# A hybrid decoder block on one core: ranking block by block, first row dots in retention, one convolution term on ScalarE

## The edit

Ranking goes token block by token block (t outer, head inner) and makes the row indices of a block right behind its heads; the pieces of this work are counted in units and put between the mixers' instructions (`rank_some`, `units`). Fetches of the first block begin at tile 14 of pass two, in the middle of retention, in a ring of 4 buffers, then 6, then 8. Their dots read the tokens from a copy in SBUF until PSUM is free of retention. The softmax of the three blocks moves to the start of stage A. Of the short convolution the copy of the two carried columns and the first term (scale and bias) move from VectorE to ScalarE, in both passes. The numbers of dots due come out of the constants as follows.

| dots done by | before | after |
|---|---|---|
| tile 40 of pass two | 3 | 55 |
| tile 64 | 85 | 125 |
| end of pass two (104) | 207 | 240 |
| 216 | 515 | 539 |
| end of stage A (`A_DOTS`) | 541 | 565 |
| left for stage B, of 896 | 355 | 331 |

```diff
 def rate(tile):
-    if tile < PICKED_AT or <last two tiles of M2 and O, first two of A>:
+    if tile < 14 or <the same>:
         return 0
+    if tile < 24:
+        return (10, 20, 30, 15, 28, 0, 15, 30, 30, 15)[tile - 14]
     if tile < 2 * S1:
-        return 34
+        return 15 if tile < 26 else 24 if tile < 2 * C_PAIR else 29 if tile < 2 * M2_PAIR else 32
     if tile >= SHIFT_ROWS:
         return 20
-    return 28
+    return 27 if tile < 2 * S1 + LEAD + SPAN * (ND - 1) else 28
+def units(tile):
+    if tile < 2 * M1_PAIR + 2:
+        return 0
+    return 6 if tile < 2 * C_PAIR else 1 if tile < 2 * M2_PAIR else 5 if tile < 2 * O_PAIR else 3

+RING_1 = (0, 1, 6, 7)
+RING_2 = (0, 1, 2, 3, 6, 7)
 def asked(tile):
-    return min(due(tile), due(tile - 3) + 3) if tile > SHIFT_ROWS else due(tile)
+    if tile > SHIFT_ROWS:
+        return min(due(tile), due(tile - 3) + 3)
+    if tile <= RANKED[1]:
+        return min(due(tile), due(tile - 2) + len(RING_1))
+    return min(due(tile), due(tile - 2) + len(RING_2)) if tile <= RANKED[2] else due(tile)
 # gather, on GpSimd
                 if k == 0:
-                    pool.wait_ge(idx_ready, NS)
-                    pool.wait_ge(atok_in, 2)
-                if k == NS * P:
-                    pool.wait_ge(idx_ready, NB)
+                    pool.wait_ge(atok_moved, 2)
+                if k % P == 0 and k < UDOTS:
+                    pool.wait_ge(idx_ready, t + 1)
+                if BEFORE[k] is None and 2 <= HOMES[k] < 6:
+                    pool.wait_ge(idx_ready, HOMES[k] // 2 + 1)
 # convolution, on ScalarE
                         act.copy(alike(sg[ps][:, :], ps), cols(main[k], ps)).then_inc(main_drained[k], 1)
+                        if ps:
+                            act.copy(pb[:, 0:2], row_of(conv_end, j)).then_inc(z_begun, 1)
+                        act.wait_ge(main_drained[s_ch], pair_ch + 2)
+                        if ps == 0:
+                            act.copy(row_of(conv_end, j), pb[:, w:w + 2]).then_inc(z_begun, 1)
+                        act.wait_ge(z_used, DC * ps + j + 1)
+                        act.activation(z[ps][:, :], pb[:, 2:w + 2], ACT.Identity, bias=bend[1], scale=bend[0]) \
+                            .then_inc(z_begun, 1)
 # convolution, on VectorE
-                        dve.wait_ge(z_used, DC * ps + j + 1)
-                        steps.then(dve.tensor_scalar(zs[:, :], pb[:, 2:w + 2], c_of(2), c_of(3), ALU.mult, ALU.add))
+                        dve.wait_ge(z_begun, 2 * (DC * ps + j) + 2)
 # the tokens of the first blocks: kept in SBUF, then put in PSUM
+            for t in range(2):
+                act.copy(kept_tokens(t), atok[t][:, :].rearrange("p (c d) -> p c d", c=DC)).then_inc(atok_moved, 1)
 # ranking, on VectorE
             def sparse_parts():
-                for n in range(NS * PH):
-                    yield from rank_sparse(n)
-                    yield
+                for t in range(NS):
+                    for h in range(PH):
+                        for _ in rank_sparse(t, h):
+                            yield 1
+                        yield 1
+                    pick_places(s_ix[:, t, :, :], s_pos)
+                    yield 4
+                    for which in range(2):
+                        yield from row_key(t, which)
+                    steps.mark(dve.scalar_tensor_tensor(s_idx[:, t, :], ...))
+                    dve.sem_inc(idx_ready, 1)
+                    yield 2
+            def spend(tile, units):
+                had = at_dot[0]
+                dot_until(due(tile))
+                rank_some(units - 3 * (at_dot[0] - had))
 # dot
-                    if k < UDOTS:
+                    if k < UDOTS and not up[0]:
+                        g3 = got[:, :].rearrange("p (c d) -> p c d", c=DC)
+                        dve.tensor_tensor_reduce(g3, g3, kept_tokens(0), 1.0, 0.0, ALU.mult, ALU.add,
+                                                 s_dot[:, n:n + 1]).then_inc(dot_done, 1)
+                    elif k < UDOTS:
 # gated, pass two
-                        if n < 2:
-                            rank_some(24 if n == 0 else 8 * NS * PH)
-                        if n == 1:
-                            for t in range(NS):
-                                pick_begin(s_top[:, t, :, :], s_gsum)
-                        if 1 <= n <= 2 * NS:
-                            pick_sparse(*divmod(n - 1, 2))
 # start of stage A
+            for t in range(NS):
+                pick_begin(top_of(t), s_sums[t])
+            rank_first(PH - 1)
+            for t in range(NS):
+                pick_end(t, top_of(t), s_sums[t], s_gate[:, t * P:(t + 1) * P])
             weigh_sparse(0)
-            rank_first(PH - 1)
```

More of the change, by code:

```diff
@@ L111 @@
 ROW_STEPS = V_STEPS - 5
+RANKED = (12, 46, 96)
 def rate(tile):
-    if tile < PICKED_AT or 2 * O_PAIR - 2 <= tile < 2 * O_PAIR or 2 * Q_PAIR - 2 <= tile < 2 * Q_PAIR \
+    if tile < 14 or 2 * O_PAIR - 2 <= tile < 2 * O_PAIR or 2 * Q_PAIR - 2 <= tile < 2 * Q_PAIR \
             or 2 * S1 <= tile < 2 * S1 + 2:
         return 0
+    if tile < 24:
+        return (10, 20, 30, 15, 28, 0, 15, 30, 30, 15)[tile - 14]
     if tile < 2 * S1:
-        return 34
+        return 15 if tile < 26 else 24 if tile < 2 * C_PAIR else 29 if tile < 2 * M2_PAIR else 32
     if tile >= SHIFT_ROWS:
         return 20
-    return 28 if tile < 2 * S1 + LEAD + SPAN * (ND - 1) else 28
+    return 27 if tile < 2 * S1 + LEAD + SPAN * (ND - 1) else 28
[3 more added lines that the diff above has]
+    return 6 if tile < 2 * C_PAIR else 1 if tile < 2 * M2_PAIR else 5 if tile < 2 * O_PAIR else 3
 RATES = [rate(tile) for tile in range(2 * S1 + NE)]
@@ L131, in due @@
     return min(sum(RATES[:min(tile, LAST_ROWS)]) // 10, UDOTS + P)
+FIRST_UP = due(25)
 A_DOTS = due(LAST_ROWS)
@@ L192, in row_homes @@
     for k in range(DOTS):
-        ring = RING if k < due(SHIFT_ROWS) else RING_END if k < A_DOTS else RING_B
+        ring = RING_1 if k < due(RANKED[1]) else RING_2 if k < due(RANKED[2]) else \
+            RING if k < due(SHIFT_ROWS) else RING_END if k < A_DOTS else RING_B
         home = min(ring, key=lambda r: last.get(r, -1))
@@ L385, in build @@
         conv_end = lay("conv_end", [P, DC, 2], F32)
-        s_top = lay("s_top", [P, NS, PH, TOPK], F32)
         lay = region(set2 + 48 * 1024)
@@ L404, in build @@
         sc = lay("sc", [P, NS, 2 * PH, NKEYS], F32)
-        lay = region(set1 + 40 * 1024)
-        s_eq = lay("s_eq", [P, PH * TOPK, TOPK], BF16)
+        lay = region(tmp0 + 12800)
         s_pos = [lay(f"s_pos{i}", [P, PH, TOPK], U32) for i in range(2)]
-        s_picked = lay("s_picked", [P, 3, P], F32)
-        s_gsum = lay("s_gsum", [P, PH], F32)
+        lay = region(tmp0 + 12800 + 2048)
+        s_picked = lay("s_picked", [P, 2, P], F32)
+        s_sums = [lay(f"s_sums{t}", [P, PH], F32) for t in range(NS)]
+        s_same = nc.alloc_sbuf_tensor_at("s_same", [P, DC, 2 * T], BF16, offset=res0)
+        s_eq = s_same[:, :, 4 * P:6 * P].rearrange("p h (k a) -> p h k a", a=TOPK)
         lay = region(set1)
@@ L491, in v_tile, with kept_tokens, top_of @@
             return halves[n % 4 // 2][:, n % 2, :]
+        def kept_tokens(t):
+            return res[:, :, t * P:(t + 1) * P]
+        def top_of(t):
+            return s_gate[:, t * P:(t + 1) * P].rearrange("p (h a) -> p h a", h=PH)
         def rstd_of(norm, ps):
@@ L534, in build @@
         merged_done = sem("merged_done")
+        z_begun = sem("z_begun")
         z_ready = sem("z_ready")
@@ L545, in build @@
         atok_in = sem("atok_in")
+        atok_moved = sem("atok_moved")
         tops_ready = sem("tops_ready")
@@ L1307, in mixers @@
                             after(base + M1_PAIR + n, s)
-                        if n == 2:
-                            for t in range(NS):
-                                act.wait_ge(tops_ready, t + 1)
-                                act.activation(s_top[:, t, :, :], s_top[:, t, :, :], ACT.Exp).then_inc(exp_done, 1)
                 with act.Fori(0, DC // 2) as i:
@@ L1317, in mixers @@
                         act.copy(alike(sg[ps][:, :], ps), cols(main[k], ps)).then_inc(main_drained[k], 1)
+                        j, w, pb = 2 * i + k, WIDTH[ps], pbuf[ps]
+                        bend = [convc[:, bass.ds(j, 1), q:q + 1].rearrange("p a q -> p (a q)") for q in (2, 3)]
+                        s_ch, pair_ch = (3 * k + 1) % 2, base + C_PAIR + 3 * i + (3 * k + 1) // 2
+                        if ps:
[6 more added lines that the diff above has]
+                            .then_inc(z_begun, 1)
                         if ps:
@@ L1404, in _ @@
             scores_in(PH - 1, 1)
+            for q in res_st:
+                act.wait_ge(q, 16)
+            for t in range(2):
+                act.copy(kept_tokens(t), atok[t][:, :].rearrange("p (c d) -> p c d", c=DC)).then_inc(atok_moved, 1)
             def tokens_up():
@@ L1409, in tokens_up @@
```

(96 more changed lines are left out.)

## The computation

```python
def reference(x, p, ...):                    # x: (1, 1024, 1024) float32
    a = rms_norm(h, g_mix)                   # token mixers
    q, k, v, g_ret, cb, cc, ch, gate_r, gate_c = split(a @ w_in)
    y_ret = (silu(g_ret) * group_norm(retention(q, k, v))) @ w_ret_up     # 4 heads
    z = causal_short_conv(cc * ch, conv_w, conv_b)                        # 3 taps and a bias
    y_conv = (cb * z) @ w_conv_up
    h = h + (sigmoid(gate_r) * y_ret + sigmoid(gate_c) * y_conv) @ w_out
    h = h + peer_ffn(rms_norm(h, g_ffn))
    h = h + sigmoid(rms_norm(h, g_ple) @ w_ple_gate) * (p @ w_ple_proj)
    return rms_norm(h, g_final)

def peer_ffn(a):                             # 8 heads, 2 x 128 keys, 16384 experts
    s1, s2 = scores of the two halves of a @ w_q against k1, k2
    v1, i1 = top_k(s1, 16); v2, i2 = top_k(s2, 16)
    top_s, top_pos = top_k(all pairs v1 + v2, 16)
    idx, gate = experts of top_pos, softmax(top_s)          # 128 experts a token
    act = gelu(einsum('td,ted->te', a, u[idx]))
    return einsum('te,ted->td', gate * act, v[idx])
```

## Where the time went without the edit

| | |
|---|---|
| median of 3 runs | 3542.7 us (3537.08 to 3545.64) |
| profiled execution, its own time | 3539.91 us |
| span of its trace | 3538.1 us |
| mean granted TensorE clock | 0.966 |
| busy, share of the span | TensorE 93%, VectorE 73%, GpSimd 64%, ScalarE 34% |
| indirect DMAs (row fetches) | 469.82 MB of 902.04 MB moved |

### One profiled run, no edit

The page is one execution under the profiler, slowest core; times in us unless marked ns, Lnnn a source line. Parts: engine busy times, 40 slices in busy tenths (PEclk is TensorE's granted clock), DMA queues, the critical chain, the costliest instruction groups (busy, mean ns, idle before and its releaser), DMA issues. The chain is left out here.

```text
span 3538.1 us, 58536 instructions
## 1 busy us (share of the span) xinstructions
PE 3277.5 (93%) x22299; PEld 3207.5 (91%) x22299; DVE 2596.8 (73%) x4396; ACT 1201.6 (34%) x1904; POOL 2280.9 (64%) x1554
## 2 busy tenths in 40 slices
PE   8899999989999899899999999999898889888897
PEld 7899999989999899799999999998898889888886
DVE  5614468868897667988999997646776767777767
ACT  2210131132211233345655665643232332322232
POOL 6588774324778576576666666766666676666755
PEclk9999999999999999999999999999999999999999
DMA  4244432213989788798988989988999999999823
GB/s 159 81 125 124 138 119 68 62 50 97 312 308 331 253 280 294 254 344 320 327 328 318 338 322 323 345 313 302 340 345 345 318 346 327 334 351 331 325 98 102
DMA packets 334260, 902.04 MB, mean 255 GB/s; under 512 B 29680, under 2 KB 119280, under 8 KB 330992
## 3 DMA queue, kind: packets, MB, share of 16 engines
q0 software_dynamic: 129024, 469.82, 35.8%
q1 hardware_dynamic: 92160, 296.69, 25.8%
q10 hardware_dynamic: 112880, 132.93, 11.0%
HBM read 815.18 MB, written 84.15 MB: 254 GB/s over the span
## 5 line engine op out<-in xcount | busy, mean ns | idle before, releaser
L1885 DVE SCALAR_TENSOR_TENSOR scr<-rows,s_dot,scr 128x1024 f32<-128x1024 f32 x444 | 570.5, 1285 | 277.9 <-DMA rows<-v_rows,s_idx 236.7
L803 PE MATMUL main<-mix_hi,w_hi 128*128 128x288 f32 (+2 forms) x2808 | 656.5, 308 | 49.1 <-POOL w_lo L675 38.3
L675 POOL TENSOR_TENSOR w_lo<-raw,w_hi 128x1024 fp32r<-128x1024 f32 x206 | 531.7, 2581 | 259.8 <-ACT w_hi L1201 257.9
L803 PE MATMUL main<-mix_lo,w_hi 128*128 128x288 f32 (+2 forms) x2808 | 644.5, 304 | 0.0
L803 PE MATMUL main<-mix_hi,w_lo 128*128 128x288 f32 (+2 forms) x2808 | 644.3, 304 | 0.0
L1108 PE MATMUL main<-h_hi,v_hi 128*128 128x288 f32 x2048 | 460.6, 308 | 111.9 <-POOL v_lo L757 56.8
L1878 DVE CUSTOM_DVE_ANT_0 rows<-rows,scr 128x1024 f32<-128x1024 f32 x448 | 519.9, 1215 | 50.8 <-PE main L803 37.2
L710 POOL DMA_INDIRECT rows<-u_rows,s_idx x384 | 385.9, 1005 | 212.9 <-DVE s_dot L1878 141.4
L803 PEld LDWEIGHTS main<-mix_hi,w_hi 128*128 128x128 f32 x2808 | 466.3, 191 | 56.2 <-POOL w_lo L675 42.6
L803 PE MATMUL main<-a_hi,w_hi 128*128 128x320 f32 (+1 forms) x1728 | 466.4, 324 | 20.7 <-POOL w_lo L675 8.6
L803 PEld LDWEIGHTS main<-mix_lo,w_hi 128*128 128x128 f32 x2808 | 468.1, 191 | 0.0
(11 more groups left out here) (283 smaller groups left out, 5091.7 us busy)
## 6 DMA issues: line engine op xcount, KB each, us to landing
raw<-stream SPq DMA_DIRECT2D x480, 512.0 KB, 3.9
gate_d<-gbuf ACTq DMA_DIRECT2D x18, 2048.0 KB, 10.8
act_d<-actb ACTq DMA_DIRECT2D x120, 288.0 KB
gate_in<-gate_d ACTq DMA_DIRECT2D x30, 1152.0 KB, 29.1
h<-act_d SPq DMA_DIRECT2D x120, 288.0 KB, 6.1
rows<-u_rows,s_idx POOLq DMA_INDIRECT x384, 6.4
rows<-v_rows,s_idx POOLq DMA_INDIRECT x384, 7.7
score_d<-stage ACTq DMA_DIRECT2D x16, 320.0 KB, 4.7
```

Source lines behind the costliest of these rows:

```text
L675: pool.tensor_tensor(w_lo[:, s, :], raw[:, s, :], w_hi[:, s, :].bitcast(F32), ALU.subtract) \
L803: last = pe.matmul(main[s][:, dst:dst + n], wt[:, s, c * P:(c + 1) * P], rows[:, c, src:src + n], start=(c == 0 and wt is w_hi and rows is ...
L1885: dve.scalar_tensor_tensor(acc[:, :], got[:, :], s_dot[:, t * P + n:t * P + n + 1], acc[:, :], ALU.mult, ALU.add).then_inc(dot_done, 1)
```

## Timing with the edit

Slower: a run takes 1.7% more time than it did.

The changed kernel takes 3602.5 us (3596.74 to 3610.47) against 3544.2 us before: ratio 1.0169, 95% interval 1.0139 to 1.0198. It was forecast to gain 35 us and it lost 58. The traced execution spans 3594.9 us against 3538.1, so its trace can be set beside the one of before.

The account below looks back on a forecast made before the run. The prediction held that the flow of rows and weights, not TensorE, sets stage B's pace. It summed 3542.7 - 38 (stage B) + 3 (pass two) = 3508 us, range 3480 to 3542 us, with chance 0.8 of faster.

Parts of the forecast that it names:

- the convolution gives some back: 17 us for the scaled term that goes to ScalarE: Pass two: VectorE's 40 us for 33 added rows is partly offset by 8 x 2.136 = 17 us moved to ScalarE.
- The allowance of 3 us for dots in front of retention's own steps: Pass two: 33 added rows hardly raise VectorE's load; 3 us lost for dots standing before retention's own steps.
- The 38 us in stage B: Stage B: 24 rows fewer (355 to 331), at 1.55 us a row by DMA rate, save about 38 us.
- Stage A, "no change": Stage A: 9 rows fewer, but it begins with the softmax of three blocks, so no change in time.
- The strongest way to the other side: Pass two: late indices or dots delay GpSimd's splits, four-buffer ring; costs 50 us, leaving 3555 us; slower overall 0.13.
- a second copy of that delay: Pass two's convolution: its new handover to ScalarE repeats the delay of GpSimd's splits, counted within the 50 us.

## Afterwards

### Why the prediction was wrong

**Main cause.** The change costs 58 us (3544.2 to 3602.5 us) because the convolution's first term was put on ScalarE in front of a cast that TensorE needs. Behind retention in pass two ScalarE also makes the high part of every streamed weight tile. The new term waits for VectorE's product of a channel's second tile, which comes only when TensorE has finished that tile; the cast for the third tile stood behind it, GpSimd's subtraction behind the cast, TensorE behind the subtraction. Eight channels, waits of up to 7.5 us each (51.7 us in all), and a granted clock of 0.89 in that stretch instead of 1.00: the same 1440 matmuls took 287.7 us and not 220.0, with 49.5 us more of idle time and 18.2 us more of busy time. With that cast issued in front of the term, and all else of the change kept, the kernel took 3535.2 us (before: 3539.1); with only the term moved to ScalarE in the old kernel, it took 3604.2 us. Pass one is a control that was there from the start: it has the same new term, but GpSimd makes both halves of its weights, and the first 555 us agree to within some 2 us in both traces, with no wait of TensorE for weights in either.

The Trainium skill says in "PSUM — Partial Sum Buffer", section "Engine vs sequencer instructions", that the queues of ScalarE, VectorE and GpSimdE are strictly first in, first out. The trace agrees: at the first channel the cast stood behind a term that waited 8.95 us, until 903.0 us, though its data were there (the weight stream moved nothing from 896 to 904 us).

**The step that failed: "the convolution gives some back: 17 us for the scaled term that goes to ScalarE".** It counted the term as work taken from VectorE, by its duration, and did not ask what stands behind it in ScalarE's stream. Eight terms of 0.92 us in the wrong place cost 64 us (end of pass two 1308.7 us, with the cast first 1244.8 us). The low load of ScalarE (34% busy) said nothing of this: it was idle while it did the harm. The credit itself was smaller: with the right order, the term on ScalarE gave 10 us against the term on VectorE by the medians (3535.2 and 3545.1 us, intervals against the old kernel overlapping). Part of the 17 us came back in VectorE's next subtraction, which took 21.9 us for the eight channels, and not 11.4, when the term alone was moved in the old kernel.

**The allowance of 3 us for dots in front of retention's own steps** was too small. With the cast first, pass two still ended 15.7 us later than before, and 9.8 us of that arise at one place, the last head of retention. There TensorE waits 9.4 us for the states and had waited 2.2, because VectorE has three row dots ahead of the second gate and the states; the schedule before did no extra work between its two gates. Counted by matmuls, TensorE is level with the old kernel in front of that wait (4209 matmuls by 740.0 us there, 4210 by 739.9 us here) and 9.8 us late some time behind it (5080 by 880.0 and by 889.8 us). What the longer wait does not explain, about 2.6 us, fits the slower matmuls behind it: two of them, of the query with the carried state, took 0.64 us and not 0.39. The convolution adds 1.8 us. The last 4 us lie between there and the end of pass two, where TensorE now waits 3.7 us for weights and had waited for none; why is open.

**The 38 us in stage B.** The size was right for rows that are simply left out: without its last 24 rows the old kernel had stage B 37.2 us shorter and was 33 us faster, though its blocks of rows, too, ended some steps later. The change brought only 17. The sum took rows as a flow with one price and left out that they are tied to steps, and the new schedule moved the steps at which the blocks end. With the same 331 rows spread over 124 steps instead of 123, so that blocks end behind steps 4, 52, 100, 123 and not 4, 51, 99, 122, the kernel (with the cast first) was 26 us faster than the old one (3520.1 and 3546.5 us); with the old ends it was 4 (3535.2 and 3539.1 us). Stage B accounts for 12 of these 22 us in the trace. So 12 of the missing 20 us hang on how the rows lie on the steps; whether on the block ends or on the pace, and why, stays open, as do the other 8.

**Stage A, "no change"**, held: 4.4 us less.

**The strongest way to the other side** was forecast as GpSimd's splits held up by late dots in a ring of four buffers, 3555 us. The last link was the right one (TensorE waits for GpSimd's split), the first was not: GpSimd waited for ScalarE's cast. Its own waits for dots from 600 to 1400 us rose only from 37.3 to 46.8 us, and the old kernel, with eight buffers and no early dots, lost as much from the term alone. The handover to ScalarE was named there only as a second copy of that delay; in the old kernel it made the whole loss by itself (3604.2 us). That its 3555 us lay on the side to which the result fell was luck, since its first link was not the one at work.

### What to carry to other kernels

Before work is moved to an engine that looks idle, write down what that engine does next and who waits for it: an instruction that has to wait delays all that stands behind it in the stream, and its price is that wait, not its duration. Put what others need first. And where work is paced by steps, a change of its count moves every later deadline: check where the deadlines fall, not only how many units are left.

### What the runs showed of the hardware

A row dot with both inputs in SBUF is not always as fast as one with an input in PSUM. In the changed kernel the 163 dots against PSUM traced in pass two took 1.193 to 1.224 us; the 20 against the copy in SBUF had nearly the same median (1.224 against 1.216 us) and reached 3.416 us (line: count, then ns least, median, most, first and last start):

```profile
L1947 DVE CUSTOM_DVE_ANT_0 rows<-rows,scr x163: 1193/1216/1224, 788.2 to 1297.1; 128x1024 f32<-128x1024 f32 x163
L1944 DVE CUSTOM_DVE_ANT_1 rows<-rows,res x20: 1215/1224/3416, 664.3 to 755.4; 128x1024 f32<-128x1024 f32 x20
```

The long ones stand beside GpSimd's weight splits. VectorE's timeline, and then GpSimd's:

```profile
734.41 2.05 DVE L1944 CUSTOM_DVE_ANT_1 rows<-rows,res 128x1024 f32<-128x1024 f32 x1
...
736.39 3.42 DVE L1944 CUSTOM_DVE_ANT_1 rows<-rows,res 128x1024 f32<-128x1024 f32 x1
```

```profile
733.75 1.64 POOL L698 CAST w_hi<-raw 128x1024 fp32r<-128x1024 f32 x1 [3.60 <-issue]
735.46 3.26 POOL L700 TENSOR_TENSOR w_lo<-raw,w_hi 128x1024 fp32r<-128x1024 f32 x1
```

With the cast first the 20 dots took 1.584 us on average, 7 us more in all than at their median; they stand in retention's last heads, in front of the states that TensorE waited 9.4 us for. The Trainium skill, "SBUF — State Buffer", section "SBUF: two separate sides", states that a VectorE instruction with two SBUF inputs and a GpSimd one that reads SBUF exclude each other for a whole instruction; these rows agree: the dot of 3.42 us begins 0.9 us behind the start of a split of 3.26 us and ends 1.1 us behind its end.
